# VectorE order in a hybrid attention layer: the near values ahead of the maxima, the table's halving ahead of the reciprocals

## The chip, the cores and the metric

The program runs on the 8 cores of one Trainium2 chip. Every core runs the same instructions on its own 128 query positions and a halo of 2, and no core waits for another. The metric is the device time in microseconds of the slowest core. Each core has five engines with a program of their own: TensorE (PE, matmuls and transposes into PSUM), VectorE (DVE), ScalarE (ACT), GpSimd (POOL) and SyncE (SP, which here issues the loads). They meet at semaphores: an instruction adds to a semaphore when it is done, and another engine waits until it has reached a value.

## The reference, cut to what matters

The layer normalises `x`, projects it with one large matrix, and mixes tokens in two ways. The differential attention has 8 heads; each takes two softmax maps over all earlier keys and subtracts one from the other. The dilated attention has 4 heads, each over three groups of keys: near ones (window 128, every key), and two groups of far ones (every 4th, every 16th key), combined as if they were one softmax. Both take a linear penalty on the distance, with a slope that halves from head to head in the differential part:

```python
s = s - slopes[:, None, None, None] * dist.astype(jnp.float32)
p = jax.nn.softmax(s, axis=-1)
a = p[:, :, 0] - lam * p[:, :, 1]
```

Gates, an output projection, a cross attention into 256 memory tokens, a gated MLP and a last normalisation follow.

## The kernel before, in words

Products that need more than one pass are split: `hi` is a matrix rounded to the fp32r type and `lo` the rest, and PE forms hi*hi, hi*lo and lo*hi. For the weights GpSimd makes both parts, the rounding on line 707 and the subtraction on line 709, each on a 128x1024 tile. PE's order of work is written out by hand, and so is the order on each other engine. There is no planner: an engine that waits holds up all that stands behind it in its own list.

**The dilated heads.** PE forms the near scores of all four heads (lines 1023 and 1026), then goes on with the near values: head by head it projects them (lines 964 to 966, `project_window`), and after the projection of head h it transposes those of head h-1 (`turn_near_values`, a transpose on line 845). That transpose waits for VectorE to have moved the projected values of head h-1 out of PSUM. The list of VectorE around it is:

- the sums of scores and distance table with the row maxima: five from far scores (lines 1597 and 1598), five from near scores in PSUM (lines 1602 and 1604);
- the two maxima of each row combined (line 1608) and negated (line 1610), both on 128x5 numbers in SBUF; ScalarE's five exponentials (lines 2134 and 2135) wait for the second;
- `take_near_values(0)` and `(1)`: the projected near values, from PSUM, times a row of factors in SBUF (lines 1620 and 1621);
- clears (lines 1644 and 1646), then `normalise(0)` and `(1)`, `take_near_values(2)`, `normalise(2)` to `(4)`, `take_near_values(3)`. `normalise(r)` takes the reciprocal of the sum of exponentials (line 1627) and scales the row (line 1631, 128x768; line 1640 for the halo). PE's transposes of the weights (line 845, `turn_near`) wait for all of them.

**The differential heads.** For each head h VectorE takes the keys out of PSUM (`take_keys`, line 1415, in two halves), finishes the halo of head h-1 (lines 1689 to 1705), makes low parts (lines 1735 and 1430), adds the distance table to the scores with the row maxima (lines 1741 and 1746), negates the maxima (lines 1749 and 1750), and waits for ScalarE's exponentials (line 2178). Then come the reciprocals of their sums (line 1753), a factor (line 1755), the second half of the values (line 1682), the scaling of map 0 (line 1757), the difference of the two maps (line 1760), the shares for the halo (line 1762), and `next_slope(h+1)`: it halves the two distance tables in place (line 1711 on 128x1024, line 1712 on 128x256), for the next head. The difference goes to PE as transposes (line 845) under the next head's second key projection. PE's second key projection (`project`, line 819) waits until the first half of the keys has been taken out of its bank, on line 1415.

The semaphores in play are `dl_sum`, `dl_max` and `dl_neg` for the maxima, `pj_free` for projections taken out of PSUM, `df_neg` and `df_exp` around ScalarE's exponentials, and `diff_table`, which counts the halvings.

Of the kernel before, what the change touches and what calls it, by code (L numbers as in the profile page):

```python
# [21 lines left out]
ALU = mybir.AluOpType  # L22
# [19 lines left out]
DIFF_H = 8  # L42
# [248 lines left out]
def trunk_layer(nc, x, mem, w_stream, columns, ident, lambdas, final_gain, bias_diff, bias_diff_halo, bias_dil, bias_dil_halo, out):  # L291
# [4 lines left out]
    with ExitStack() as ctx:  # L296
# [3 lines left out]
        def sem(name):  # L300
            return ctx.enter_context(nc.semaphore(name))
# [24 lines left out]
        dl_mx, dl_m = dl_small[:, 1:11], dl_small[:, 11:16]  # L326
# [21 lines left out]
        def view(at, n):  # L348
            return attn[:, at:at + n]
# [103 lines left out]
        dl_s, dl_sum, dl_max, dl_neg, dl_exp, dl_rec, dl_prob, dl_zero = (  # L453
            sem("dl_" + n) for n in ("s", "sum", "max", "neg", "exp", "rec", "prob", "zero"))
# [22 lines left out]
        def banks(b, n):  # L477
            return ps[:, b:b + -(-n // HALF), :].rearrange("p b n -> p (b n)")[:, 0:n]
# [5 lines left out]
        def pj(key, n, rows=P):  # L484
            return ps[0:rows, pj_bank(key), 0:n]
# [30 lines left out]
        def by_block(ap):  # L516

            return ap.rearrange("p (i c r) -> p r c i", c=2, r=4)
# [28 lines left out]
        def over(ap, n):  # L547

            return ap.unsqueeze(1).to_broadcast([P, n, ap.shape[-1]])
# [861 lines left out]
        def _(dve):  # L1411
# [9 lines left out]
            def take_keys(h, i):  # L1421
                at = slice(i * HALF, (i + 1) * HALF)
                take(("k", h, i), k_rows[:, at], rstd_x[:, at])

            def low_keys(h, i):

                at = slice(i * HALF, (i + 1) * HALF)
                dve.wait_ge(df_s, 4 * h + 1)
                dve.wait_ge(k_rounded, KEYS_NO["k", h, i] + 1)
                dve.tensor_tensor(k_lo[:, at], k_rows[:, at], k_hi[:, at].bitcast(F32), ALU.subtract).then_inc(k_ready, 1)  # L1430
# [170 lines left out]
            for r in range(4):  # L1601
# [1 line left out]
                                         ALU.add, ALU.max, dl_mx[:, 5 + r:6 + r]).then_inc(dl_max, 1)  # L1603
            dve.tensor_tensor_reduce(dl_ph[:, 0:n1], ps[:, SC + 2, 0:n1], dl_bh[:, 0:n1], 1.0, -3e38, ALU.add, ALU.max,
                                     dl_mx[:, 9:10]).then_inc(dl_max, 1)
            dve.wait_ge(dl_sum, 5)
            dve.wait_ge(dl_max, 5)
            dve.tensor_tensor(dl_m, dl_mx[:, 0:5], dl_mx[:, 5:10], ALU.max).then_inc(dl_neg, 1)
            dve.wait_ge(dl_neg, 1)
            dve.tensor_scalar(dl_m, dl_m, -1.0, None, ALU.mult).then_inc(dl_neg, 1)  # L1610

            def take_near_values(h):

                key = ("dv", h)
                if h >= 2:

                    dve.wait_ge(tb_full, TURN["v1", h - 2] + 1)
                dve.wait_ge(pj_ready, FILL[key] + 1)
                rows = pj(key, DIL_KEYS_1).rearrange("p (b i) -> p b i", b=NB)
                dve.tensor_tensor(dl_vT[h % 2][:, 0:2 * P].rearrange("p (b i) -> p b i", b=NB), rows[:, :, 2:], rstd_window[:, :, 96:], ALU.mult)  # L1620
                dve.tensor_tensor(dl_vT[h % 2][:, 2 * P:].rearrange("p (b i) -> p b i", b=NB), rows[:, :, 0:2], rstd_window[:, :, 94:96],
                                  ALU.mult).then_inc(pj_free, 1)
# [17 lines left out]
                    dve.tensor_scalar(out_ap, part, rd, None, ALU.mult).then_inc(dl_prob, 1)  # L1640

            take_near_values(0)
            take_near_values(1)
            dve.memset(view(4160, 2 * P + 2 * P + 16 + 4 * P), 0.0).then_inc(dl_zero, 1)
            for slot in range(2):
# [40 lines left out]
            def finish_halo(h):  # L1686

                dve.wait_ge(df_s, 4 * h + 4)
                dve.tensor_reduce(neg_all, shared_stats[:, 0:PARTS], AX_X, ALU.min).then_inc(df_neg, 1)
                dve.wait_ge(df_exp, 4 * h + 4)  # L1690
                dve.tensor_tensor_reduce(part_scratch, part_weights, sign_mask, 1.0, 0.0, ALU.mult, ALU.add, own_weight)
                dve.tensor_tensor_reduce(part_stats[:, 24:28], part_weights, shared_stats[:, PARTS:2 * PARTS], 1.0, 0.0, ALU.mult, ALU.add,
                                         den_all).then_inc(df_coef, 1)
                dve.wait_ge(df_coef, 2 * h + 2)
                dve.reciprocal(rdh, den_all).then_inc(df_rec, 1)
                dve.wait_ge(df_rec, 2 * h + 2)
                dve.tensor_scalar(df_ph, df_ph, rdh, own_weight, ALU.mult, ALU.mult).then_inc(df_halo, 1)

            def turn_halo(h):

                dve.wait_ge(df_halo, h + 1)
                if h:

                    dve.wait_ge(tb_full, TURN["o", h - 1] + 1)
                dve.transpose(df_aT[:, :, OWN:], df_ph.rearrange("p (b q) -> p b q", b=NB)).then_inc(df_turned, 1)

            def next_slope(h):

                if h:
                    dve.wait_ge(diff_table, 2 * h)  # L1710
                    dve.tensor_scalar(df_bias, df_bias, 0.5, None, ALU.mult).then_inc(diff_table, 1)
                    dve.tensor_scalar(df_bias_h, df_bias_h, 0.5, None, ALU.mult).then_inc(diff_table, 1)
                    return
                dve.wait_ge(diff_table_in, 32)
                dve.tensor_scalar(df_bias.rearrange("p (r c i) -> p r c i", r=4, c=2), by_block(df_raw), 0.5, None,
                                  ALU.mult).then_inc(diff_table, 1)
                dve.wait_ge(diff_table, 1)
                for i in range(PARTS):
                    part = slice(i * TURN_BLOCK, (i + 1) * TURN_BLOCK)
                    last = dve.tensor_scalar(df_bias_h[part].rearrange("p (r c i) -> p r c i", r=4, c=2),  # L1720
                                             by_block(df_raw_h[part, i * S // PARTS:(i + 1) * S // PARTS]), 0.5, None, ALU.mult)
                last.then_inc(diff_table, 1)

            for h in range(DIFF_H):
                take_keys(h, 0)
                if h:
                    finish_halo(h - 1)
                    turn_halo(h - 1)
                if h == 0:
                    for r in range(4):  # L1730
                        take_weighed(r)
                    next_slope(0)
                key = ("q", h)
                dve.wait_ge(q_rounded, h + 1)
                dve.scalar_tensor_tensor(q_lo[:, :], pj(key, Q), DIFF_SCALE, q_hi[:, :].bitcast(F32), ALU.mult,
                                         ALU.subtract).then_inc(pj_free, 1)
                take_keys(h, 1)
                for i in range(2):
                    low_keys(h, i)
                dve.wait_ge(diff_table, 2 * h + 2)  # L1740
                dve.tensor_tensor_reduce(df_ph, halo_bank, df_bias_h, 1.0, -3e38, ALU.add, ALU.max, mxh).then_inc(df_max, 1)
                take_values(h, 0)

                for m in range(2):
                    dve.wait_ge(df_s, 4 * h + m + 2)
                    dve.tensor_tensor_reduce(df_p[m], banks(SC + 2 * m, S), df_bias, 1.0, -3e38, ALU.add, ALU.max,
                                             mx[:, m:m + 1]).then_inc(df_max, 1)
                dve.wait_ge(df_max, 3 * h + 3)
                dve.tensor_scalar(nm, mx, -1.0, None, ALU.mult).then_inc(df_neg, 1)  # L1749
                dve.tensor_scalar(nmh, mxh, -1.0, None, ALU.mult).then_inc(df_neg, 1)  # L1750

                dve.wait_ge(df_exp, 4 * h + 2)
                dve.reciprocal(rd, den).then_inc(df_rec, 1)
                dve.wait_ge(df_rec, 2 * h + 1)
                dve.tensor_scalar(coef, rd[:, 1:2], neglam, None, ALU.mult).then_inc(df_coef, 1)
                take_values(h, 1)
                dve.tensor_scalar(df_p[0], df_p[0], rd[:, 0:1], None, ALU.mult).then_inc(df_scaled, 1)
                dve.wait_ge(df_coef, 2 * h + 1)
                dve.wait_ge(df_scaled, h + 1)
                dve.scalar_tensor_tensor(df_a, df_p[1], coef, df_p[0], ALU.mult, ALU.add).then_inc(df_comb, 1)  # L1760
                dve.wait_ge(df_exp, 4 * h + 3)
                dve.tensor_tensor(shared_in.rearrange("p (s j) -> p s j", j=PARTS), own_stats.unsqueeze(2).to_broadcast([P, 2, PARTS]),
                                  over(part_mask, 2), ALU.mult).then_inc(df_hstat, 1)
                if h < DIFF_H - 1:
                    next_slope(h + 1)

            for j in range(2 * NK):
                key = ("gate", j)
# [602 lines left out]
```

## Time and profile before

| | us |
|---|---|
| median of 3 runs | 733.48 |
| the three runs | 733.48, 716.39, 735.53 |
| the profiled execution | 715.9 |
| its span (core 6, the slowest) | 713.4 |
| fastest core of the profiled execution (core 3) | 691.7 |
| PE busy on core 6 | 701.3 |
| VectorE busy on core 6 | 328.1 |
| GpSimd busy on core 6 | 170.2 |

The span runs from the first to the last instruction of a core. The profiled execution took 2.5 us more than the span of its slowest core. Cores 0 to 5 of it took 691.7 to 695.3 us at a mean granted TensorE clock of 0.997 to 0.999 of full speed, cores 6 and 7 took 713.4 us at 0.956. The profile page is that of core 6; the trace has all eight cores.

### The profile page before, as it was taken

The numbers are of one execution on the slowest core, as the hardware profiler recorded it, in microseconds if no ns is written. First come the engines' busy times: TensorE is split into PE (matmuls) and PEld (weight loads), VectorE is DVE, ScalarE is ACT, GpSimd is POOL, SyncE is SP. The second block draws the span as 40 slices with busy tenths as digits, with TensorE's granted clock in tenths as the row PEclk, the third lists the DMA queues.
The fourth block names the chain that finished last, engine by engine and source line by source line (L and its number), as shares of the span: only waits on it lengthen the run. The fifth ranks groups of instructions, "written<-read, shape, count | busy, mean of one in ns | idle before, by whom it ended". The sixth has DMA issues, their size and how long they took to land.

```text
span 713.4 us, 12352 instructions; the slowest of 8 cores (691.7 to 713.4 us)
## 1 busy us (share of the span) xinstructions
PE 701.3 (98%) x5137; PEld 649.1 (91%) x5137; DVE 328.1 (46%) x730; ACT 197.2 (28%) x440; POOL 170.2 (24%) x111
## 2 busy tenths in 40 slices
PE   8999999999999999999999999999999999999996
PEld 4899999999999988888889888889999989999995
DVE  0665113232757334464373364533221423667775
ACT  4672102343241003121131211222011213543342
POOL 0320530501710340070061033000100002545542
PEclk9888888888999999999999999999999999999999
DMA  8995499700827751053412104005899968999960
GB/s 225 332 304 183 133 262 316 206 1 2 207 60 212 260 177 59 2 142 95 119 49 71 60 1 119 28 3 159 261 314 332 324 206 243 329 319 322 319 209 30
DMA packets 44582, 124.74 MB, mean 175 GB/s; under 512 B 4200, under 2 KB 15336, under 8 KB 44016
## 3 DMA queue, kind: packets, MB, share of 16 engines
q1 hardware_dynamic: 41728, 115.57, 53.6%
q10 hardware_dynamic: 2800, 8.39, 3.3%
q8 instruction: 41, 0.67, 0.4%
q14 instruction: 13, 0.11, 0.0%
HBM read 117.13 MB, written 6.82 MB: 174 GB/s over the span
## 4 chain that ended last, share of the span: by engine, by line
PE 90%; DVE 5%; issue 1%; DMA 1%; ACT 1%; POOL 0%; SPq 0%; DVEq 0%; POOLq 0%; ACTq 0%
PE ps L1265 16%; PE ps L831 9%; PE ps L936 5%; PE ps L923 5%; PE ps L924 4%; PE ps L925 4%; PE ps L880 4%; PE ps L1006 4%; PE ps L819 3%; PE ps L821 3%; PE ps L820 3%; PE ps L1068 3%; PE ps L845 3%; PE ps L991 2%; PE ps L1085 2%; PE ps L1353 2%
## 5 line engine op out<-in xcount | busy, mean ns | idle before, releaser
L1265 PEld LDWEIGHTS ps<-xg,tail_raw 128*128 128x128 f32 x832 | 96.4, 190 | 1.8 <-issue 0.4
L1265 PE MATMUL ps<-xg,tail_raw 128*128 128x130 f32 x832 | 97.4, 275 | 0.0
L707 POOL TENSOR_SCALAR w_hi<-raw 128x1024 fp32r<-128x1024 f32 x22 | 26.6, 1208 | 215.8 <-PE ps L925 116.4
L923 PE MATMUL ps<-w_hi,h_hi 128*128 128x256 f32 x256 | 74.3, 290 | 0.0
L924 PE MATMUL ps<-w_lo,h_hi 128*128 128x256 f32 x256 | 72.3, 283 | 0.0
L925 PE MATMUL ps<-w_hi,h_lo 128*128 128x256 f32 x256 | 72.3, 282 | 0.0
L831 PE MATMUL ps<-h_own,raw 128*128 128x130 f32 x576 | 71.5, 284 | 0.0
L831 PEld LDWEIGHTS ps<-h_own,raw 128*128 128x128 f32 x576 | 69.0, 198 | 0.0
L793 POOL TENSOR_TENSOR d_lo<-tail_raw,d_hi 128x1024 fp32r<-128x1024 f32 x22 | 52.9, 2406 | 48.2 <-ACT d_hi L2249 48.2
L709 POOL TENSOR_TENSOR w_lo<-raw,w_hi 128x1024 fp32r<-128x1024 f32 x24 | 60.1, 2506 | 6.7 <-ACT w_hi L1951 4.9
L1896 DVE TENSOR_TENSOR mm<-cv,ab 128x128 f32<-128x128 f32 x22 | 48.5, 2205 | 25.3 <-ACT cv L2242 25.3
L923 PEld LDWEIGHTS ps<-w_hi,h_hi 128*128 128x128 f32 x256 | 48.9, 191 | 6.4 <-issue 5.8
L819 PE MATMUL ps<-h_hi,w_hi 128*128 128x512 f32 x128 | 52.9, 413 | 0.9 <-DVE k_rows L1415 0.9
L821 PE MATMUL ps<-h_hi,w_lo 128*128 128x512 f32 x128 | 50.3, 393 | 0.0
L820 PE MATMUL ps<-h_lo,w_hi 128*128 128x512 f32 x128 | 50.1, 391 | 0.0
L924 PEld LDWEIGHTS ps<-w_lo,h_hi 128*128 128x128 f32 x256 | 49.0, 191 | 0.2
L925 PEld LDWEIGHTS ps<-w_hi,h_lo 128*128 128x128 f32 x256 | 49.0, 191 | 0.0
L713 POOL TENSOR_TENSOR small<-small,neg_half 66x2 f32<-66x2 f32 (+4 forms) x6 | 7.7, 1279 | 146.6 <-DVE small L1419 139.6
L2178 ACT ACTIVATE attn<-attn,small 128x1024 f32<-128x1024 f32 x16 | 18.3, 1143 | 80.0 <-DVE small L1749 80.0
L1415 DVE TENSOR_TENSOR k_rows<-ps,rstd_x 128x512 f32<-128x512 f32 x16 | 11.0, 689 | 55.2 <-PE ps L821 55.2
L936 PE MATMUL ps<-raw,mn_f 128*128 128x128 f32 x256 | 35.1, 308 | 0.0
L880 PE MATMUL ps<-mn_f,raw 128*128 128x256 f32 x128 | 33.5, 422 | 1.1 <-DMA raw<-w_stream 0.7
(286 smaller groups left out, 1370.5 us busy)
## 6 DMA issues: line engine op xcount, KB each, us to landing
tail_raw<-w_stream SPq DMA_DIRECT2D x102, 512.0 KB, 9.1
raw<-w_stream SPq DMA_DIRECT2D x81, 512.0 KB, 6.6
x_by_token<-xt_st ACTq DMA_DIRECT2D x8, 512.0 KB, 9.0
raw<-x_by_token SPq DMA_DIRECT2D x8, 512.0 KB, 5.9
attn<-x SPq DMA_DIRECT2D x6, 512.0 KB, 12.9
wk<-w_stream SPq DMA_DIRECT2D x8, 256.0 KB, 7.1
wk<-w_stream SPq DMA_DIRECT2D x4, 512.0 KB, 12.5
raw<-w_stream SPq DMA_DIRECT2D x6, 256.0 KB, 6.1
```

The lines of the kernel that those rows point to most:

```text
L709: pool.tensor_tensor(lo, raw_tile(n), hi.bitcast(F32), ALU.subtract).then_inc(w_ready, 1)
L793: pool.tensor_tensor(d_lo[:, f % DOWN_SPLIT, :], down_tile(f), d_hi[:, f % DOWN_SPLIT, :].bitcast(F32), ALU.subtract).then_inc(d_ready, 1)
L819: pe.matmul(out_ap, w_hi[:, place, k, :], hi[:, k, cols], start=(k == 0), stop=False)
L820: pe.matmul(out_ap, w_hi[:, place, k, :], lo[:, k, cols], start=False, stop=False)
L821: last = pe.matmul(out_ap, w_lo[:, place, k, :], hi[:, k, cols], start=False, stop=(k == NK - 1))
L831: last = pe.matmul(pj(key, Q), raw_tile(n)[:, k, :], h_own[:, k, :], start=(k == 0), stop=(k == NK - 1))
L880: last = pe.matmul(pj(key, MEM), raw_tile(W_MEM + n)[:, k, :], mn_f[:, k, :], start=(k == 0), stop=(k == NK - 1))
L923: pe.matmul(out_ap, hi[:, k, tokens], w_hi[:, place, k, :], start=(k == 0), stop=False)
L924: pe.matmul(out_ap, hi[:, k, tokens], w_lo[:, place, k, :], start=False, stop=False)
L925: last = pe.matmul(out_ap, lo[:, k, tokens], w_hi[:, place, k, :], start=False, stop=(k == NK - 1))
L936: last = pe.matmul(pj(key, 2 * P)[:, i * P:(i + 1) * P], mn_f[:, k, j * P:(j + 1) * P], raw_tile(n)[:, k, :], start=(k == 0 and i == 0), s ...
L1265: last = pe.matmul(ps[:, pair_bank(key), j * Q:(j + 1) * Q], raw_tile(n)[:, k, :], source[:, k, :], start=(k == 0), stop=(k == NK - 1))
```

## The change: two moves in VectorE's list

The call `take_near_values(0)` (lines 1620 and 1621 for head 0) moves ahead of the two waits and the two instructions that combine and negate the maxima (lines 1605 to 1610). The call `next_slope(h + 1)` (lines 1711 and 1712) moves from the end of a differential head to the place behind the negated maxima (lines 1749 and 1750), ahead of the wait for the exponentials. No instruction is added or removed, no wait is dropped, and no other engine's list changes.

```diff
-            dve.wait_ge(dl_sum, 5)
-            dve.wait_ge(dl_max, 5)
-            dve.tensor_tensor(dl_m, dl_mx[:, 0:5], dl_mx[:, 5:10], ALU.max).then_inc(dl_neg, 1)
-            dve.wait_ge(dl_neg, 1)
-            dve.tensor_scalar(dl_m, dl_m, -1.0, None, ALU.mult).then_inc(dl_neg, 1)
-
             def take_near_values(h):
...
             take_near_values(0)
+            dve.wait_ge(dl_sum, 5)
+            dve.wait_ge(dl_max, 5)
+            dve.tensor_tensor(dl_m, dl_mx[:, 0:5], dl_mx[:, 5:10], ALU.max).then_inc(dl_neg, 1)
+            dve.wait_ge(dl_neg, 1)
+            dve.tensor_scalar(dl_m, dl_m, -1.0, None, ALU.mult).then_inc(dl_neg, 1)
             take_near_values(1)
...
                 dve.tensor_scalar(nm, mx, -1.0, None, ALU.mult).then_inc(df_neg, 1)
                 dve.tensor_scalar(nmh, mxh, -1.0, None, ALU.mult).then_inc(df_neg, 1)
+                if h < DIFF_H - 1:
+                    next_slope(h + 1)
 
                 dve.wait_ge(df_exp, 4 * h + 2)
                 dve.reciprocal(rd, den).then_inc(df_rec, 1)
...
                                   over(part_mask, 2), ALU.mult).then_inc(df_hstat, 1)
-                if h < DIFF_H - 1:
-                    next_slope(h + 1)
```

## Rows read from the trace of the kernel before

**Rows 1.** Page: busy time of each engine, and the chain that ended last, by engine.

```profile
PE 701.3 (98%) x5137; PEld 649.1 (91%) x5137; DVE 328.1 (46%) x730; ACT 197.2 (28%) x440; POOL 170.2 (24%) x111
PE 90%; DVE 5%; issue 1%; DMA 1%; ACT 1%; POOL 0%; SPq 0%; DVEq 0%; POOLq 0%; ACTq 0%
```

**Rows 2.** Span of the slowest core, with its mean granted TensorE clock.

```profile
core 6: 713.4 us, clock 0.956
```

**Rows 3.** PE's waits on core 6: for whom, total us, times, longest.

```profile
PE ps L819 <- DVE k_rows L1415: 0.9, 3, 0.3
```

**Rows 4.** Timeline of VectorE, core 0, around the maxima: start, us, engine, line, operation, tiles.

```profile
171.24 0.16 DVE L1608 TENSOR_TENSOR dl_small<-dl_small 128x5 f32<-128x5 f32 x1
171.44 2.25 DVE L1610 TENSOR_SCALAR dl_small<-dl_small 128x5 f32<-128x5 f32 x1
173.60 0.41 DVE L1620 TENSOR_TENSOR attn<-ps,rstd_x 128x256 f32<-128x256 f32 x1
...
181.53 0.43 DVE L1620 TENSOR_TENSOR attn<-ps,rstd_x 128x256 f32<-128x256 f32 x1 [0.38 <-PE ps L966]
```

**Rows 5.** Timeline of GpSimd, core 0, same stretch.

```profile
171.31 2.35 POOL L709 TENSOR_TENSOR w_lo<-raw,w_hi 128x1024 fp32r<-128x1024 f32 x1
```

**Rows 6.** Timeline of PE, core 0: transposes of near values, heads 0 and 3.

```profile
174.15 0.55 PE L845 MATMUL ps<-idn,attn 128*128 128x128 f32 x3 [1.38 <-DVE attn L1621]
...
182.98 0.49 PE L845 MATMUL ps<-idn,attn 128*128 128x128 f32 x3
```

**Rows 7.** Timeline of VectorE, core 6, around the maxima.

```profile
191.92 0.17 DVE L1610 TENSOR_SCALAR dl_small<-dl_small 128x5 f32<-128x5 f32 x1
192.00 0.41 DVE L1620 TENSOR_TENSOR attn<-ps,rstd_x 128x256 f32<-128x256 f32 x1
...
195.87 2.55 DVE L1631 TENSOR_SCALAR attn<-attn,dl_small 128x768 f32<-128x768 f32 x1
...
198.93 0.62 DVE L1631 TENSOR_SCALAR attn<-attn,dl_small 128x768 f32<-128x768 f32 x1
...
201.52 0.17 DVE L1621 TENSOR_TENSOR attn<-ps,rstd_x 128x16 f32<-128x16 f32 x1
```

**Rows 8.** Timeline of GpSimd, core 6, same stretch.

```profile
191.96 2.39 POOL L709 TENSOR_TENSOR w_lo<-raw,w_hi 128x1024 fp32r<-128x1024 f32 x1
...
195.44 2.56 POOL L709 TENSOR_TENSOR w_lo<-raw,w_hi 128x1024 fp32r<-128x1024 f32 x1
```

**Rows 9.** Timeline of PE, core 6: transpose of near values, head 3.

```profile
201.87 0.49 PE L845 MATMUL ps<-idn,attn 128*128 128x128 f32 x3
```

**Rows 10.** Timeline of VectorE, core 6, end of differential head 1.

```profile
300.30 0.17 DVE L1753 RECIPROCAL small<-small 128x2 f32<-128x2 f32 x1 [2.39 <-ACT attn L2178]
...
306.19 1.00 DVE L1762 TENSOR_TENSOR part_stats<-small,part_stats 128x8 f32<-128x8 f32 x1
307.12 0.68 DVE L1711 TENSOR_SCALAR attn<-attn 128x1024 f32<-128x1024 f32 x1
307.72 2.45 DVE L1712 TENSOR_SCALAR attn<-attn 128x256 f32<-128x256 f32 x1
310.09 0.68 DVE L1415 TENSOR_TENSOR k_rows<-ps,rstd_x 128x512 f32<-128x512 f32 x1
```

**Rows 11.** Timeline of GpSimd, core 6, same stretch.

```profile
301.35 1.06 POOL L707 TENSOR_SCALAR w_hi<-raw 128x1024 fp32r<-128x1024 f32 x1 [35.96 <-PE ps L925]
...
305.15 2.03 POOL L707 TENSOR_SCALAR w_hi<-raw 128x1024 fp32r<-128x1024 f32 x1
307.26 2.76 POOL L709 TENSOR_TENSOR w_lo<-raw,w_hi 128x1024 fp32r<-128x1024 f32 x1
```

**Rows 12.** Timeline of PE, core 6, same stretch: second key projection, then transposed differences.

```profile
310.82 0.50 PE L819 MATMUL ps<-h_hi,w_hi 128*128 128x512 f32 x1 [0.29 <-DVE k_rows L1415]
...
312.32 0.60 PE L845 MATMUL ps<-idn,attn 128*128 128x128 f32 x4
```

**Rows 13.** Timeline of VectorE, core 6, end of head 2, the second halving.

```profile
336.72 0.29 DVE L1712 TENSOR_SCALAR attn<-attn 128x256 f32<-128x256 f32 x1
```

## The prediction

> **What bounds the kernel now.** I read the page first: PE is busy for 701.3 of 713.4 us, 98%, and the chain that ended last lies on PE for 90% [rows 1, 2]. VectorE has half its time free. So an edit of VectorE's order can only give back what PE loses in waits, and the second view was PE's waits, core by core. They are short. Two of them lead into lines that the change moves.
>
> The first is the transpose of the near values of head 0: on core 0 PE stood 1.38 us for line 1621 [rows 6]. Cores 0, 1, 2 and 4 have such a row (1.38 to 1.48 us); cores 3, 5, 6 and 7 have none. The timeline of VectorE tells why: the negation of the maxima, five numbers in a row, took 2.25 us on core 0 and 0.17 on core 6 [rows 4, 7]. On core 0 it began at 171.44, inside GpSimd's subtraction (171.31 to 173.66), and ended with it, at 173.69 [rows 5]. On core 6 it began at 191.92, just ahead of the next subtraction at 191.96 [rows 8]. An instruction of VectorE that reads and writes SBUF alone is held up while GpSimd works. The near values read PSUM and are not held: 0.41 us on core 6 from 192.00, under that same subtraction [rows 7, 8]. The negation stood ahead of the near values, and PE paid for it on half of the cores, by the chance of where it fell.
>
> The second is PE's second key projection, which waited three times on core 6 for line 1415, 0.9 us together [rows 3]; all eight cores have three such rows of 0.28 or 0.29, in heads 2, 4 and 6. There the halvings at the end of the head before took from 307.12 to 310.09, and the keys were taken right behind them [rows 10]; 2.45 us of it is the small table, held by GpSimd's subtraction of 307.26 [rows 11]. After a head of the other parity the small table takes 0.29 us [rows 13].
>
> **The change, part by part.** *Halving.* Nothing is added: 0.68 + 0.29 us per head move into the wait for the exponentials, in which VectorE is idle for 2.39 us [rows 10, 13]. GpSimd's next work there begins at 301.35, after that wait, having idled 35.96 [rows 11], so the tables should take the free price, 0.97, and the reciprocal stays at 300.30. If that cover were gone, with the held price of 0.68 + 2.45 = 3.13, the reciprocals would be 0.74 late; the difference of the maps, which ends at line 1762's start, 306.19, is not transposed until 312.32 [rows 10, 12], 6.1 us on, so PE would still not see it. Behind the halo's shares the list is now free at 307.1 rather than 310.1, three microseconds ahead, and the three waits of 0.28 go: **minus 0.85 us on every core**. Ends: 0 (something else is late there) and minus 0.9 (all of rows 3). I take 0.85, since line 1415 started right behind the halving.
>
> *Near values, the four cores that stall.* The pair of instructions ends some 0.5 us behind the last maximum, near 171.7 on core 0, and PE wants it at 174.15 - 1.38 = 172.77: the wait goes [rows 4, 6]. What is late next is the same step of head 3: PE took it at 182.98, now at 181.60; VectorE was free 0.38 ahead of 181.53, at 181.15, and needs 0.34 + 0.17, so 181.66 [rows 4, 6, 7]. That returns some 0.1: **minus 1.3 us on these cores**. Ends: 0 and minus 1.48.
>
> *Near values, the four that do not stall.* Here the move costs. The combining and the negation begin 0.5 us later, on core 6 near 192.1 in place of 191.7, which is inside the subtraction of 191.96 to 194.35 [rows 8]; the negation, then, ends some 2.4 us later than its 192.09, and with it begin ScalarE's exponentials and VectorE's scalings. No row shows this case. The scalings have slack of their own: in the kernel before the second was held to 198.42 by the subtraction of 195.44 [rows 7, 8]. Now the first is held by it, and the second follows: 0.62 and a reciprocal, some 0.75 more. Head 3's near values end at 201.68 + 0.75 = 202.4, and PE wants them at 201.87 [rows 7, 9]. **Plus 0.6 us**. Ends: 0 (the combining slips through as before) and plus 2.2 (the whole 2.4 arrives, less the 0.2 of slack). I take 0.6, since it is what the row of the second scaling leaves.
>
> Queues: neither moved step issues a DMA, and SP and GpSimd have no wait on a halving of head 1 or later, nor on the maxima. Behind the moved near values stand only the maxima; the near values' own wait, for a projection that PE ends ahead of the near scores, is long met.
>
> Sum: four cores minus 0.85 - 1.3 = minus 2.15, four cores minus 0.85 + 0.6 = minus 0.25. The profiled execution of 715.9 us ended with core 6, one of the second kind: 715.65. The median shown, 733.48, is 17.6 us above that execution, and two of the three runs lie at 733 to 736; the clock of rows 2 shows that such differences come from the granted clock, which nothing here touches. Which core is last in such a run no row tells, so I take the mean of the two kinds, minus 1.2: **732.3 us**.
>
> On the hold the trace and the Trainium skill can be set side by side. The row: line 1762, which reads two tensors of SBUF, took 1.00 us under GpSimd's rounding of 305.15 to 307.18 [rows 10, 11]. The Trainium skill (page "SBUF — State Buffer", section "SBUF: two separate sides") says that VectorE and GpSimd share a pair of ports as an exclusive lock, that whichever starts first has it for its whole instruction, and that two SBUF inputs or a two-port mode are enough on VectorE's side; the trace agrees. By that rule the combining would be held by the subtraction and the negation a second time, by the rounding that follows it, so that the exponentials would start some 3.5 us late instead of 2.4. The first rival has the price of that.
>
> **The rivals.** *Slower: the maxima are caught, and PE pays all of it.* Place: lines 1608 and 1610 on the cores where they slipped in ahead of the subtraction. It decides when the late exponentials, and no longer the subtraction of 195.44, set the pace of the scalings. Price: 2.2 us less the 0.85 of the halving, plus 1.35: 734.8. Held twice, a further 1.05 (a rounding, [rows 11], is 1.06 alone): 735.9. For it: core 6 stood clear of the subtraction by 0.04 us only, and any delay of the maxima puts it inside. Against it: the second scaling's 2.55 us, which swallows most. Chance 0.15.
>
> *The time is handed back.* PE arrives earlier at the next things that it needs, and these come no sooner (weights by DMA, GpSimd's split weights): then 0 of the 1.3 and 0.85 stays, 733.5. For it: all of GpSimd's splits run back to back in this stretch [rows 8]. Against it: the splits are for heads further on, and loads are released by PE's own progress. Chance 0.2.
>
> *The change does not do what it says*: the near values wait for something else than the maxima. Against it: on core 0 they started as the negation ended, with no idle time of VectorE between [rows 4]. Chance 0.03, at 733.5 too.
>
> **How the numbers follow.** The forecast, minus 0.25 to minus 2.15, has 0.62. Every case moves the time by under 0.4%; 2%, about what a measurement of this kernel can tell from no change, is 14.7 us. The range is that of the three runs moved by the cases: from 715.9 - 2.2 = 713.7, rounded to 713.5, to 735.53 + 1.35 = 736.9, rounded to 737. It is the runs' own spread that makes it wide; the cases alone would span 731.3 to 735.9. Within 2%: 0.9. The rest is what runs that lie 19 us apart may show without cause: 0.06 faster (the cases lean to the faster side), 0.04 slower.
>
> **What would show it.** In the changed kernel: no core with a PE wait for line 1621 on head 0; PE's waits for line 1415 down from three to none; the halvings at 0.68 and 0.29 us in the gap ahead of line 1753, which keeps its place; the negation at 2 us or more on nearly all cores, and short waits of PE, under 1 us, for the near values of head 3. I am wrong if PE waits 2 us or more on head 3's near values or on the scaled rows, if line 1753 comes later than now, or if PE's waits are gone and the span of a full-clock core (695.3 us at most now) isn't 1 to 2 us shorter.

## The result, and the profile after

The changed kernel took **715.84 us** (median of 9 runs), the kernel before 719.26 (9 runs, the three of the prediction among them). Single executions lie 20 us and more apart with the clock that a die is granted, so the ratio is taken over undisturbed runs alone: **0.9965 [0.9948, 0.9982]**, 2.5 us less. Measured a second time beside the kernel before, it was 0.9972 [0.9957, 0.9987]. The gain is small, well under 2%, but clear of zero, and about twice the 1.2 us of the sum.

The page after (busy time; chain by engine) answers to [rows 1]:

```profile
PE 701.8 (98%) x5137; PEld 650.4 (91%) x5137; DVE 324.2 (45%) x730; ACT 197.0 (28%) x440; POOL 169.1 (24%) x111
PE 92%; DVE 2%; DMA 2%; issue 1%; ACT 1%; POOL 0%; DVEq 0%; POOLq 0%; ACTq 0%
```

PE is as busy as before (the page is now that of core 1); of the chain, VectorE's part fell from 5% to 2%. The spans, with each core's granted clock, answer to [rows 2]:

```profile
core 1: 713.3 us, clock 0.953
...
core 6: 710.6 us, clock 0.957
```

All eight cores lie between 710.6 and 713.3 at 0.953 to 0.957, so this is to be read beside core 6 of before. PE's waits on core 1 (for whom, total us, times, longest) answer to [rows 3]:

```profile
PE ps L1068 <- DMA raw<-x_by_token: 1.1, 1, 1.1
PE ps L845 <- ACT attn L2018: 1.0, 1, 1.0
...
PE ps L845 <- DVE attn L1615: 0.2, 1, 0.2
```

The three waits for line 1415 are gone, on every core, and on no core does PE wait for the near values of head 0. What is left of this place is the last line, the near values of head 3: 0.2 to 0.4 us on cores 1, 2, 6 and 7.

VectorE on core 1 around the maxima (start, us, engine, line, operation, tiles) answers to [rows 4, 7]; near values are now lines 1614 and 1615, combining and negation 1639 and 1641, the scaling 1625:

```profile
192.96 0.42 DVE L1614 TENSOR_TENSOR attn<-ps,rstd_x 128x256 f32<-128x256 f32 x1
193.30 0.17 DVE L1615 TENSOR_TENSOR attn<-ps,rstd_x 128x16 f32<-128x16 f32 x1
193.38 0.16 DVE L1639 TENSOR_TENSOR dl_small<-dl_small 128x5 f32<-128x5 f32 x1
193.57 2.23 DVE L1641 TENSOR_SCALAR dl_small<-dl_small 128x5 f32<-128x5 f32 x1
...
197.43 2.24 DVE L1625 TENSOR_SCALAR attn<-attn,dl_small 128x768 f32<-128x768 f32 x1
...
203.50 0.17 DVE L1615 TENSOR_TENSOR attn<-ps,rstd_x 128x16 f32<-128x16 f32 x1
```

PE's transposes of the near values of heads 0 and 3 on that core answer to [rows 6, 9]:

```profile
194.52 0.49 PE L845 MATMUL ps<-idn,attn 128*128 128x128 f32 x3
...
203.72 0.55 PE L845 MATMUL ps<-idn,attn 128*128 128x128 f32 x3 [0.25 <-DVE attn L1615]
```

On this core the negation is held as it was on core 0 of [rows 4], but behind the near values, which are ready 1.05 us ahead of PE (193.47 against 194.52). The first scaling is then held in its turn, and head 3 pays 0.25.

VectorE on core 1 at the end of differential head 1 answers to [rows 10]; the halvings are now lines 1710 and 1711, the reciprocal 1754:

```profile
299.69 0.69 DVE L1710 TENSOR_SCALAR attn<-attn 128x1024 f32<-128x1024 f32 x1
300.29 0.29 DVE L1711 TENSOR_SCALAR attn<-attn 128x256 f32<-128x256 f32 x1
302.16 0.17 DVE L1754 RECIPROCAL small<-small 128x2 f32<-128x2 f32 x1 [1.58 <-ACT attn L2177]
...
308.04 1.00 DVE L1763 TENSOR_TENSOR part_stats<-small,part_stats 128x8 f32<-128x8 f32 x1
310.41 0.69 DVE L1415 TENSOR_TENSOR k_rows<-ps,rstd_x 128x512 f32<-128x512 f32 x1 [1.37 <-PE ps L821]
```

Both tables take their free price in the gap, which keeps 1.58 us of its 2.39. The keys of line 1415 wait for PE, no longer PE for them: VectorE stands idle for 1.37 us ahead of them, where in [rows 10] they followed on the held table.

**Two measures** finer than the median serve below. One is PE's own way between fixed matmuls, read from the traces: from the first near scores (line 1023) to the first weighing (line 1068), and from the first to the last halo scores (line 1193), seven heads. It is compared where the granted clock was 1.00 throughout the stretch; the rows of before are those of its first profile. The other is the mean span of all cores whose mean granted clock was about the same (0.918 to 0.926, or 0.994 and more), over all executions of a kernel; the figure after ± is its standard error.

```
                                  near scores     first to last
                                  to weighing     halo scores
before, cores with negation held  22.4 to 22.5    208.3 to 209.4
before, the other cores           20.8 to 21.0    208.4 to 209.5
after                             21.0 to 21.4    206.8 to 208.0

clock 0.92:  before 732.3 ± 0.1 (246 cores), near values alone 732.0 ± 0.1 (94),
             halving alone 730.7 ± 0.1 (90), GpSimd waits 732.2 ± 0.1 (92)
clock 1.0:   before 693.6 ± 0.2 (96), four steps 691.3 ± 0.2 (46), head 3 first 690.6 ± 0.2 (55)
clock 1.0, other chip:  before 693.2 ± 0.2 (92), the change 691.2 ± 0.2 (91),
             head 3 first 690.9 ± 0.4 (28)
```

### The profile page after: what moved, and what is told of

Read it like the earlier page. It is cut to its first block, busy times and chain, and to the rows that moved or that the text cites. A ratio compares the mean times of both kernels' runs of the same rounds, so it can differ in the third digit from the quotient of the medians.

```text
span 713.3 us, 12352 instructions; the slowest of 8 cores (710.6 to 713.3 us)
## 1 busy us (share of the span) xinstructions
PE 701.8 (98%) x5137; PEld 650.4 (91%) x5137; DVE 324.2 (45%) x730; ACT 197.0 (28%) x440; POOL 169.1 (24%) x111
## 4 chain that ended last, share of the span: by engine, by line
PE 92%; DVE 2%; DMA 2%; issue 1%; ACT 1%; POOL 0%; DVEq 0%; POOLq 0%; ACTq 0%
PE ps L1265 16%; PE ps L831 10%; PE ps L936 5%; PE ps L923 5%; PE ps L880 5%; PE ps L924 4%; PE ps L925 4%; PE ps L819 4%; PE ps L821 4%; PE ps L820 4%; PE ps L1006 4%; PE ps L845 3%; PE ps L1068 2%; PE ps L991 2%; PE ps L1085 2%; PE ps L1353 2%
## 5 line engine op out<-in xcount | busy, mean ns | idle before, releaser
L936 PEld LDWEIGHTS ps<-raw,mn_f 128*128 128x128 f32 x256 | 35.9, 230 | 0.0
```

Of the source, the lines that this page charges most:

```text
L936: last = pe.matmul(pj(key, 2 * P)[:, i * P:(i + 1) * P], mn_f[:, k, j * P:(j + 1) * P], raw_tile(n)[:, k, :], start=(k == 0 and i == 0), s ...
```

## The experiments

**The kernel before, once more.** No edit.

> The kernel before once more, unchanged, for its time against itself and for a second trace, in which the cores may share one clock. Theory A (PE pays for the held negation of the maxima on some cores and for the late keys on all): ratio 1.000 within 0.002; on 2 to 6 of the 8 cores a PE wait of 1.3 to 1.6 us for line 1621, each with a negation (line 1610) of 2 us or more, and on every core three PE waits of 0.28 us for line 1415. Rival B (those rows were particular to that one execution, with six cores at full clock): no wait for line 1621, or waits on cores whose negation took 0.17 us.

Measured: 0.9992 [0.9963, 1.002] against itself. The chance of where the negation falls came out otherwise than in the first profile: it took 2.29 and 2.36 us on cores 0 and 6, 0.17 on the six others. VectorE, core 0:

```profile
191.32 2.29 DVE L1610 TENSOR_SCALAR dl_small<-dl_small 128x5 f32<-128x5 f32 x1
```

PE's waits of that core (for whom, total us, times, longest):

```profile
PE ps L845 <- DVE attn L1621: 1.4, 1, 1.4
...
PE ps L819 <- DVE k_rows L1415: 0.8, 3, 0.3
```

PE waited 1.4 and 1.5 us for head 0's near values on exactly those two cores, and at most 0.2 on the others; the waits for line 1415 are on all eight. So the held negation is what PE paid for; that four cores of the first profile had it, was that execution's chance. On one of the six others, core 3, where the combining took 0.90 us and the negation 0.17, PE waited 0.2 us for head 3's near values, and its way to the weighing was 21.4 us.

**The near values alone.**

```diff
             take_near_values(0)
+            dve.wait_ge(dl_sum, 5)
+            ...            # combining and negation, moved from ahead of it
             take_near_values(1)
```

> Only the first move: near values of head 0 ahead of the combined maxima; the halving stays at the end of the head. Theory A: no PE wait for the near values of head 0 on any core, 0 to 0.4 us for those of head 3, the three waits of 0.28 us for the keys still there on all cores; the slowest core gains 1.1 to 1.5 us, ratio 0.998 (0.9975 to 0.999). Rival B (the first move only shifts the wait to the scaled rows or to head 3): PE waits of 1 us or more there, ratio 1.000. Rival C (the first move makes all of the measured 0.35%): ratio 0.9965.

Measured: 0.9984 [0.9966, 1.0003], not clear of no change; over the cores 0.3 us, with a standard error of 0.1. The 1.1 to 1.5 us expected for the slowest core are not shown. The wait for head 0 is gone from all cores, the three for line 1415 stay, and cores 3 and 5 wait 0.3 us for head 3. On three cores the two small instructions are held one after the other. VectorE, core 0:

```profile
192.86 2.32 DVE L1639 TENSOR_TENSOR dl_small<-dl_small 128x5 f32<-128x5 f32 x1
195.22 0.98 DVE L1641 TENSOR_SCALAR dl_small<-dl_small 128x5 f32<-128x5 f32 x1
```

GpSimd on that core, the subtraction and the next rounding:

```profile
192.79 2.37 POOL L709 TENSOR_TENSOR w_lo<-raw,w_hi 128x1024 fp32r<-128x1024 f32 x1
195.13 1.04 POOL L707 TENSOR_SCALAR w_hi<-raw 128x1024 fp32r<-128x1024 f32 x1
```

The combining began 0.07 us inside the subtraction and ended with it; the negation began 0.09 inside the rounding and ended with that. The Trainium skill (page "SBUF — State Buffer", section "SBUF: two separate sides") gives the shared ports to whichever engine started first, for its whole instruction; the trace agrees, 2.32 and 0.98 us in place of 0.16 and 0.17. But PE paid nothing for it: on these cores it has no wait for near values at all.

**The halving alone.**

```diff
                 dve.tensor_scalar(nmh, mxh, -1.0, None, ALU.mult).then_inc(df_neg, 1)
+                if h < DIFF_H - 1:
+                    next_slope(h + 1)
...
-                if h < DIFF_H - 1:
-                    next_slope(h + 1)
```

> Only the second move: the halving ahead of the reciprocals; the near values stay behind the maxima. Theory A: the three PE waits for line 1415 are gone on all cores, the wait of 1.3 to 1.6 us for the near values of head 0 stays on some cores; the slowest core gains 0.85 us, ratio 0.9988 (0.998 to 0.9995). Rival B (freeing the end of the head moves GpSimd's splits too and is worth all of the measured 0.35%): ratio 0.9965. Rival C (nothing): 1.000.

Measured: 0.9967 [0.9949, 0.9985]; over the cores 1.6 us, standard error 0.1; PE's way over the halo scores at least 206.8 us against 208.3. This one part carries most of the change, and is worth nearly twice the 0.85 of the prediction. The ratio alone is rival B's (0.9965); its mechanism, GpSimd's splits, is not needed, for the stretch itself shows where the rest comes from. It is seen in PE's timeline of core 0 between the last query projection (line 831, a group of 16) and the keys' projection, at the end of heads 0 and 1. The kernel before (its second run):

```profile
278.60 2.04 PE L831 MATMUL ps<-h_own,raw 128*128 128x130 f32 x16
280.39 0.48 PE L819 MATMUL ps<-h_hi,w_hi 128*128 128x512 f32 x1
...
308.36 2.04 PE L831 MATMUL ps<-h_own,raw 128*128 128x130 f32 x16
310.68 0.50 PE L819 MATMUL ps<-h_hi,w_hi 128*128 128x512 f32 x1 [0.28 <-DVE k_rows L1415]
```

With the halving moved, end of head 1:

```profile
307.29 2.04 PE L831 MATMUL ps<-h_own,raw 128*128 128x130 f32 x16
309.08 0.48 PE L819 MATMUL ps<-h_hi,w_hi 128*128 128x512 f32 x1
```

From start to start it is 2.32 us with the wait and 1.79 without. The listed wait, 0.28, is counted from the end of the group (310.40), as the profile models it. Without the wait, the next matmul starts 0.25 us **ahead** of that end (309.08 against 309.33). A late operand costs both: 0.53, three times over 1.6. The trace of the kernel before has both cases side by side: 1.79 us at the ends of heads 0, 2, 4 and 6, where the keys are in time, and 2.32 us at those of heads 1, 3 and 5. So does the trace that the prediction was made from: on its core 6 the two lines start at 278.69 and 280.48 behind head 0, at 308.49 and 310.82 behind head 1.

**The hold taken away at its source.** In the kernel before, GpSimd waits for the negation ahead of one of its splits (lines of this kernel stand 2 later).

```diff
             for i, n in enumerate(SPLIT_TILES):
+                if i == SPLIT_NO[dil_tile("v", 0, DIL_H - 1)]:
+                    pool.wait_ge(dl_neg, 2)
                 split(n)
```

> The kernel before with one wait more: GpSimd begins the split of the near values' weights of head 3 only when the negated maxima are there (semaphore dl_neg at 2), so that no GpSimd instruction can lie beside the combining and the negation. VectorE's order is that of before. Theory A (the hold by GpSimd is what makes PE wait): the negation takes 0.17 us on all cores and PE's wait for line 1621 on head 0 is gone, GpSimd begins that split 0 to 2 us later; the three waits for line 1415 stay; ratio 0.998. Rival B (the order itself, two instructions and two waits ahead of the near values, makes the wait): PE still waits 0.5 us or more on some cores. Rival C (the later split is paid by PE at the projection of head 3): a PE wait at lines 964 to 966, ratio 1.000 or above.

Measured: 0.999 [0.997, 1.001]; 0.1 us over the cores. VectorE, core 0, combining and negation:

```profile
193.12 0.16 DVE L1610 TENSOR_TENSOR dl_small<-dl_small 128x5 f32<-128x5 f32 x1
193.31 0.17 DVE L1612 TENSOR_SCALAR dl_small<-dl_small 128x5 f32<-128x5 f32 x1
```

With VectorE's order untouched and the hold gone, the wait for head 0 is gone from every core: the hold made the near values late; the order only put them behind it. But every core now waits 0.2 us for head 3's near values, and PE's way to the weighing is 21.2 us, no shorter than with the change. Where two cores in eight had the long wait, as in the last trace of the kernel before, taking that away at the price of 0.2 us on all eight leaves next to nothing.

**The cover behind the reciprocals.** The changed kernel, with four steps for one halving.

```diff
-                    dve.tensor_scalar(df_bias, df_bias, 0.5, None, ALU.mult).then_inc(diff_table, 1)
-                    ...
+                    for step, factor in enumerate((0.25, 4.0, 0.25, 2.0)):
+                        ...            # both tables times factor
```

> The changed kernel, with each halving done in four exact steps (times 0.25, 4, 0.25 and 2) at its new place, so that the tables end with the same numbers. Four pairs of 0.97 us are 3.9 us where the wait for the exponentials was 2.39 us: the reciprocals of a head come some 1.5 us later than in the kernel before. Theory (the place is covered: the prediction gave it 6.1 us between the difference of the maps and its first transpose): TensorE's way from the first to the last halo scores stays at 206.8 us, no new wait of TensorE, ratio to the kernel before about 0.9965, as the change itself. Rival (the slack is smaller than it looks, for something else waits for the reciprocals, the shares of the halo above all): TensorE waits for it in every head, 7 times up to 1.5 us, ratio 1.000 to 1.01.

Measured: 0.9951 [0.9915, 0.9987]. VectorE, core 1, end of head 0:

```profile
278.26 0.15 DVE L1750 TENSOR_SCALAR small<-small 128x1 f32<-128x1 f32 x1
278.32 0.69 DVE L1711 TENSOR_SCALAR attn<-attn 128x1024 f32<-128x1024 f32 x1
...
281.72 0.29 DVE L1712 TENSOR_SCALAR attn<-attn 128x256 f32<-128x256 f32 x1
281.92 0.16 DVE L1755 RECIPROCAL small<-small 128x2 f32<-128x2 f32 x1
...
289.05 0.69 DVE L1415 TENSOR_TENSOR k_rows<-ps,rstd_x 128x512 f32<-128x512 f32 x1 [1.23 <-PE ps L821]
```

Four pairs run without a gap and outlast the wait: the reciprocal starts 3.60 us behind the first halving, where in the changed kernel it is 2.47, so about 1.1 us late. PE does not see it: 206.8 to 207.3 us over the halo scores, no new wait on any core, 1.23 us of idle time still ahead of the keys. The cover that the prediction claimed is there.

**Head 3's near values ahead of head 4's scaling.**

```diff
-            normalise(4)
             take_near_values(3)
+            normalise(4)
```

> The changed kernel, with the near values of head 3 (lines 1614 and 1615) taken ahead of the scaling of head 4's scores, whose weights the held negation has made late. Theory (the 0.2 to 0.4 us that TensorE still waits for head 3's near values is all that the late scalings cost): that wait goes, TensorE's way from the first near scores to the first weighing falls from 21.0 to 21.4 us to 20.7 to 21.0 on every core, and the ratio to the kernel before is 0.996, some 0.0005 below the change's own. Rival (the scaling of head 4 that now comes 0.5 us later is itself wanted at once): a wait of TensorE or a later weighing in its place, the way stays at 21.0 to 21.4 us, ratio 0.9965.

Measured: 0.9963 [0.9939, 0.9987]. No core waits for near values any more; PE's way to the weighing is 20.8 to 21.0 us, on all eight. PE, core 1, head 3:

```profile
180.42 0.49 PE L845 MATMUL ps<-idn,attn 128*128 128x128 f32 x3
```

(On one core PE waited 1.3 us elsewhere, within the weighing, for line 1674; with the halving alone, where this order is untouched, one core had the same wait, 1.5 us.) So the 0.2 to 0.4 us belong to head 3's place behind the late scalings. Whether the time gains by it was asked again beside the change itself, further down.

**The halo maxima ahead of the low parts of the keys**, on top of the last.

```diff
+                dve.wait_ge(df_s, 4 * h + 1)
+                dve.wait_ge(diff_table, 2 * h + 2)
+                dve.tensor_tensor_reduce(df_ph, halo_bank, df_bias_h, ...)
                 for i in range(2):
                     low_keys(h, i)
-                dve.wait_ge(diff_table, 2 * h + 2)
-                dve.tensor_tensor_reduce(df_ph, halo_bank, df_bias_h, ...)
```

> The kernel with head 3's near values first, and beside it the maxima of a head's halo scores (0.41 us, read PSUM) ahead of the low parts of that head's keys, which GpSimd can hold. In the changed kernel TensorE waits 0.2 to 0.9 us in head 0 for those maxima, behind low keys of 2.4 us. Theory (the maxima come 2.4 us sooner, the low keys only 0.4 us later): that wait goes and none takes its place, TensorE's way over the halo scores stays at 206.8 us or loses up to 0.5, ratio 0.9955. Rival (the low keys then start in the gap of GpSimd's work and are held a second time, or are wanted at once): TensorE waits for line 1430's keys instead, up to 1.5 us in head 0, ratio 0.9965 to 0.998.

Measured: 715.83 us against 717.37, with no interval; on cores at full clock 692.3 ± 0.4, which is 1.7 more than head 3 first on the same chip (690.6 ± 0.2). The rival held. VectorE, core 2, head 0:

```profile
262.02 0.42 DVE L1739 CUSTOM_DVE_ANT_0 attn<-ps,attn 128x256 f32<-128x256 f32 x1 [11.82 <-PE ps L1193]
262.37 0.08 DVE L1739 DVE_READ_ACCUMULATOR2_ANT small<- 128x1 f32 x1
262.37 4.26 DVE L1430 TENSOR_TENSOR k_lo<-k_rows,k_hi 128x512 fp32r<-128x512 f32 x2
```

PE's waits of that core:

```profile
PE ps L1210 <- DVE k_lo L1430: 0.9, 1, 0.9
```

The wait for the maxima is now one for the low keys, of the same size; PE's way over the halo scores is 206.8 to 208.0 us, as after. So this order only moves the held instruction. The 1.7 us are not in these stretches: in the trace 0.9 to 2.4 us of it lie behind the cross attention's output (line 1353), which the edit does not touch, and why is not shown. (On cores 2, 3, 6 and 7 the way to the weighing is 22.1 to 22.9 us, at a granted clock of 0.82 to 0.87 in that stretch and with no wait of PE for near values, so these four are not compared.)

**The halving doubled at its old place**, in the kernel before.

```diff
-                    dve.tensor_scalar(df_bias, df_bias, 0.5, None, ALU.mult).then_inc(diff_table, 1)
-                    ...
+                    for step, factor in enumerate((0.25, 2.0)):
+                        ...            # both tables times factor
```

> The kernel before, with the halving done in two exact steps (times 0.25 and 2) at its old place, at the end of the head: in the heads 2, 4 and 6 the keys of line 1415 come at least 0.97 us later than in the kernel before, 2 us or more where GpSimd holds the second step. Theory (TensorE pays for each of the three late keys with their whole lateness, which is the listed wait of 0.28 us and some 0.26 us more that the list leaves out, since the next matmul would have begun before the last one's end): the listed waits grow to 1.25 us or more each, and the stretch from the last query projection to the key projection, 2.32 us in the kernel before and 1.79 us with the halving moved, grows by the same 0.97 us or more, to 3.3 us or more; the way over the halo scores from 208.3 to 211 or more, ratio 1.004 or more. The other heads keep their keys on time: 1.84 us of idle time of VectorE lies ahead of them. Rival (the 0.26 us belong to something else that the moved halving sets free, not to the late keys): the stretch stays at the listed wait and 1.79 us, so 3.0 to 3.1 us for a listed wait of 1.25 us.

Measured: in the one execution with all cores near full clock 714.1 us, where the kernel before took 698.7 to 699.2 on the same chip: 15 us or 2% more, well above the 0.4% that was expected at least. VectorE, core 0, end of head 0:

```profile
285.43 0.68 DVE L1712 TENSOR_SCALAR attn<-attn 128x1024 f32<-128x1024 f32 x1
286.03 2.45 DVE L1713 TENSOR_SCALAR attn<-attn 128x256 f32<-128x256 f32 x1
288.52 1.42 DVE L1712 TENSOR_SCALAR attn<-attn 128x1024 f32<-128x1024 f32 x1
289.85 2.42 DVE L1713 TENSOR_SCALAR attn<-attn 128x256 f32<-128x256 f32 x1
```

PE on that core:

```profile
286.81 2.04 PE L831 MATMUL ps<-h_own,raw 128*128 128x130 f32 x16
292.93 0.50 PE L819 MATMUL ps<-h_hi,w_hi 128*128 128x512 f32 x1 [4.08 <-DVE k_rows L1415]
```

The second pair is held twice, so the keys are 3.8 us later, not 0.97. The question it was run for is answered: from start to start it is 6.12 us, 4.33 above the 1.79 of the moved halving, for a listed wait of 4.08. The list leaves out the same 0.25 at 4.08 as at 0.28; the rival wanted 5.87. The rest is PE's clock, in stretches of core 0 (window, us, PE busy, granted clock, DMA share, GB/s):

```profile
288.00:290.00 2.00, 0.85 (x8) 1.00 0.00 0
290.00:292.00 2.00, 0.00 (x0) 1.00 0.93 285
292.00:294.00 2.00, 1.07 (x5) 1.00 0.94 283
294.00:296.00 2.00, 2.00 (x9) 0.53 1.03 244
296.00:300.00 4.00, 4.00 (x18) 0.81 0.98 270
300.00:305.00 5.00, 5.00 (x41) 1.00 0.93 287
```

PE stood for 4.08 us, and about 1 us after it had begun again the granted clock fell; it was 0.53 from 294 to 296, close to the lower of its levels (1.2 GHz). PE's way over the halo scores is 224.5 us on this core, 17.7 more than 206.8: 3 x 4.33 = 13.0 are lateness, and 4.7, or 1.6 for each stand, are left for the clock. The two stretches bear that out: 2 us at 0.53 and 4 us at 0.81 lack 1.7 us of full clock, by estimate.

**The change again, beside head 3 first.** No edit to either.

> The changed kernel as it is, beside the kernel before, to compare the spans of single cores at the same granted clock, of which every execution gives up to eight. The halving alone shortened them by 1.6 us on average (730.7 against 732.3 at a clock of 0.92), the near values alone by 0.3 (732.0). Theory (the two parts add up, and most of the gain is the halving's): 1.9 us, 1.5 to 2.5, on average over the cores at one clock, ratio 0.997. Rival (the parts help each other, or the near values are worth more where more cores are held): 2.5 us or more on average over the cores.

> The changed kernel with the near values of head 3 ahead of the scaling of head 4's scores, a second time and beside the change itself. Theory (the wait for head 3's near values, 0.2 to 0.4 us, is all that it takes away): spans of cores at one clock 0.2 to 0.4 us shorter than the change's, on average. Rival (the 0.6 us by which its full-clock cores were shorter than those of the change with the halving in four steps, 690.6 against 691.3, are its own): 0.6 us or more. If neither is seen, the difference is zero within 0.2.

Measured: the change 0.9972 [0.9957, 0.9987]; over the cores 1.9 us, standard error 0.3, so the two parts add up (1.6 + 0.3), as the theory has it. It is also what the prediction asked of full-clock cores, 1 to 2 us. Head 3 first is 0.4 us shorter than the change at full clock, with a standard error of 0.4, and at 0.955 it is 0.4 longer (711.8 and 711.4, 20 cores each): no difference that these runs can tell. In the trace of head 3 first two cores took 22.9 us to the weighing with no wait for near values; their granted clock was 0.82 there and 1.00 on the six others, so these two are not compared. It is no slower and saves one short wait; that it is a better kernel isn't shown.

## Why the prediction was right, and where it was wrong

The prediction had the place, the mechanism and the direction. Its size was off: 1.2 us forecast, 2.5 measured by the ratio and 1.9 over cores at one clock, and the term that was too small is the halving's.

- **What bounds the kernel**: right. Both waits that the prediction named went; the others, for DMA and for other lines, come and go from core to core in both kernels. PE's later stretches did not move: 28.5 us from the last weighing to the first halo scores, 124.5 from the last halo scores to the cross attention's output (line 1353), 118.0 to 118.9 before and 118.0 to 118.6 after from there to the end. That settles the rival of a gain handed back: it had 0.2, and nothing was handed back.
- **The halving's place and price**: right. 0.69 and 0.29 in the gap, reciprocals not late, keys waiting for PE; the 6 us of cover behind were tested with four steps.
- **The halving's gain is the step that failed.** "Minus 0.85 us on every core", with "all of rows 3" as its upper end, took the list of waits for what PE loses. It measured 1.6 (730.7 against 732.3 at one clock), and the same on PE's own way over the halo scores (207.0 against 208.6 us, mean of eight cores). Each of the three late keys cost 0.53, not 0.28, because the list starts at the end of the matmul before, with which the next one would have overlapped. The bound was no bound: the row to read was PE's distance from start to start, with the same pair in a place without a wait, and the trace before had both.
- **Near values on held cores**: minus 1.3; PE's way fell from 22.4 or 22.5 us to 21.0 to 21.4, by 1.3 in the mean (22.4 to 21.2). Right, and so was what would be late next, head 3.
- **Near values on the other cores**: plus 0.6 was too much. PE's way rose from 20.8 to 21.0 us to 21.0 to 21.4, by 0.3 in the mean; head 3 waited 0.2 to 0.4 on four cores. The prediction put every such core's negation inside the subtraction, and asked for 2 us or more on nearly all cores; three had that (1, 2 and 6). On cores 4, 5 and 7 it slipped ahead of it again; on cores 0 and 3, where combining and negation were both held (2.19 + 0.98 and 2.28 + 0.98 us), PE waited for no near values. Every core that waits for head 3 has a scaling (line 1625) of 2.2 us or more, under a subtraction; on core 7, whose negation was free, two of them took 1.45 and 2.54 us, and the wait there, 0.4, is the longest. But cores 4 and 5 have one of 2.54 too, behind one of 1.1, and no such wait: a held scaling is not enough, and what else it takes is not shown.
- **The mean over the kinds of core**: the prediction weighed them four to four, minus 0.35. Near values alone measured 0.3, beside a kernel before that had two held cores of eight in its trace; with the measured 1.3 and 0.3, four to four would have given minus 0.5. The smaller cost on the others and the fewer held cores are two errors against each other, so that this term came out right by luck. How many cores were held in the executions without a trace is not known.
- **The sum**: minus 1.2 was minus 0.85 and minus 0.35; measured were minus 1.6 and minus 0.3, together 1.9, which the change itself shows over the cores. The ratio's 2.5 us, between 1.3 and 3.7 by its interval, does not tell this from more. The absolute 732.3 stood on a median of three runs, two of which lay 17 and 19 us above the third; with nine runs that median was 719.26. That 715.84 lies within the range says little, since the range is those runs' own spread.
- **The slower rival** kept 0.15 for maxima caught and PE paying all of it. They were caught, on five cores of eight by one instruction or both, and PE's wait on those was 0.3 us at most: most of the delay reached no wait of PE, as the prediction held against this rival.
- What stays open: which core ends an execution. In the second run of the kernel before the two held cores (731.5 and 732.0) were not the longest (733.2), so the gain on the slowest core can be that of either kind.

## What to carry to other kernels

A short listed wait of PE was a lower bound here, by nearly a factor of two: measure the stretch from start to start, with the wait and in a place without it, and multiply that by the number of events. Put instructions that another engine can hold into a gap of their own engine, behind everything that the bounding engine needs next, and then look for what is late next, since the hold itself only moved here. When a cost falls by chance on some of the cores, count them in several executions before a mean is made over them.

## What the runs showed of the hardware that was not expected

- An instruction of five numbers on VectorE took 0.17 us when it started ahead of GpSimd's subtraction and 2.2 to 2.4 when it started just behind that start. One slipped into a pause of GpSimd: on core 7 of the changed kernel the rounding ended at 192.87, the subtraction began at 192.96, and the negation, begun at 192.92, took 0.17. Two in a row can be held one after the other (2.32 and 0.98).
- The listed waits leave out the overlap of matmuls: 0.25 us each time, for a wait of 0.28 as for one of 4.08.
- Each stand of PE of 4.08 us (4.33 from start to start) cost about 1.6 us more than itself; the granted clock was 0.53 in a stretch of 2 us that begins about a microsecond after PE works again. So 0.97 us more of VectorE's work per head, which GpSimd's holds turned into 3.8 in three heads, made the kernel 2% slower.
